# Memory keys and values swap PSUM banks in a fused decoder block, and its steps are reordered

**Trace summary.** The page is one execution under the profiler, slowest core; times in us unless marked ns, Lnnn a source line. Parts: engine busy times, 40 slices in busy tenths (PEclk is TensorE's granted clock), DMA queues, the critical chain, the costliest instruction groups (busy, mean ns, idle before and its releaser), DMA issues.

```text
span 372.6 us, 5271 instructions; the slowest of 8 cores (367.9 to 372.6 us)
## 1 busy us (share of the span) xinstructions
PE 356.2 (96%) x1896; PEld 301.4 (81%) x1896; DVE 292.0 (78%) x406; ACT 251.3 (67%) x373; POOL 50.3 (13%) x63
## 2 busy tenths in 40 slices
PE   5799999999999999999997999999999999999996
PEld 5798999999975468888887878887677888888884
DVE  0565554454587998799897897999999999999891
ACT  2648545465437478597788985863949979887870
POOL 1003141693062300001020102000001000000000
PEclk9999999999999999999999899999999999999999
DMA  6992342576999999898999985599999999999911
GB/s 143 279 294 85 116 157 74 153 214 164 260 271 293 296 293 250 237 297 225 239 251 290 311 276 154 141 321 305 270 325 362 271 358 321 285 365 310 359 74 56
DMA packets 32998, 90.78 MB, mean 244 GB/s; under 512 B 3587, under 2 KB 6828, under 8 KB 32716
## 3 DMA queue, kind: packets, MB, share of 16 engines
q1 hardware_dynamic: 30716, 85.26, 75.2%
q10 hardware_dynamic: 2256, 5.18, 5.3%
HBM read 87.80 MB, written 2.11 MB: 241 GB/s over the span
## 4 chain that ended last, share of the span: by engine, by line
PE 62%; DVE 13%; DMA 8%; ACT 6%; issue 6%; SPq 3%; POOL 1%; ACTq 0%; DVEq 0%; POOLq 0%
PE psum L654 17%; PE psum L655 17%; PE psum L656 17%; PE psum L888 5%; DMA w_landed<-in_w_in 4%; DVE w_lo L1352 3%; ACT w_hi L1137 3%; DMA row_slot<-in_x_rows 2%; PE psum L719 2%; DMA row_slot<-in_mem_rows 2%; PE psum L750 2%; SPq L939 2%; SPq L944 1%; DVE dup L1445 1%; PE psum L679 1%
## 5 line engine op out<-in xcount | busy, mean ns | idle before, releaser
L1352 DVE SCALAR_TENSOR_TENSOR w_lo<-w_landed,vecs,w_hi 128x1024 fp32r<-128x1024 f32 (+4 forms) x89 | 94.3, 1100 | 14.5 <-ACT w_hi L1137 14.3
L1137 ACT ACTIVATE w_hi<-w_landed,vecs 128x1024 fp32r<-128x1024 f32 (+4 forms) x89 | 84.5, 1002 | 10.9 <-DMA w_landed<-in_w_in 6.5
L1351 DVE TENSOR_TENSOR w_lo<-w_landed,w_hi 128x1024 fp32r<-128x1024 f32 x52 | 61.5, 1217 | 1.5 <-ACT w_hi L1137 1.1
L1137 ACT ACTIVATE w_hi<-w_landed 128x1024 fp32r<-128x1024 f32 x52 | 53.2, 1060 | 6.7 <-PE psum L656 4.2
L654 PE MATMUL psum<-w_hi,xt_slot_hi 128*128 128x384 f32 x168 | 54.5, 324 | 0.1
L655 PE MATMUL psum<-w_lo,xt_slot_hi 128*128 128x384 f32 x168 | 53.7, 320 | 0.0
L656 PE MATMUL psum<-w_hi,xt_slot_lo 128*128 128x384 f32 x168 | 53.6, 319 | 0.0
L1112 POOL TENSOR_TENSOR head_rstd<-head_ssq,minus_half 128x8 f32<-128x8 f32 (+1 forms) x12 | 19.4, 1619 | 128.4 <-DVE head_ssq L1433 128.4
L654 PE MATMUL psum<-w_hi,xt_own_hi 128*128 128x512 f32 (+3 forms) x80 | 30.7, 384 | 4.7 <-DVE w_lo L1352 4.7
L654 PEld LDWEIGHTS psum<-w_hi,xt_slot_hi 128*128 128x128 f32 x168 | 31.6, 188 | 0.7 <-issue 0.3
L655 PEld LDWEIGHTS psum<-w_lo,xt_slot_hi 128*128 128x128 f32 x168 | 31.6, 188 | 0.0
(11 more groups left out here) (246 smaller groups left out, 730.7 us busy)
## 6 DMA issues: line engine op xcount, KB each, us to landing
w_landed<-in_w_in SPq DMA_DIRECT2D x38, 512.0 KB, 6.9
w_landed<-in_w_mlp_up SPq DMA_DIRECT2D x32, 512.0 KB, 20.1
w_landed<-in_w_mlp_down SPq DMA_DIRECT2D x32, 512.0 KB, 19.8
w_landed<-in_w_mem_kv SPq DMA_DIRECT2D x8, 512.0 KB, 14.4
w_landed<-in_w_out SPq DMA_DIRECT2D x8, 512.0 KB, 11.0
w_landed<-in_w_in SPq DMA_DIRECT2D x7, 516.0 KB, 10.4
row_slot<-in_x_rows SPq DMA_DIRECT2D x7, 512.0 KB, 7.6
xt_slot_landed<-in_x_feat SPq DMA_DIRECT2D x6, 512.0 KB, 5.0
```

What stands on the lines that cost most here:

```text
L1137: copy = lambda out, src, **scale: nc.scalar.activation(out, src, ACT.Copy, **scale)
L1351: return tt(out, psum_part, hi.bitcast(F32), ALU.subtract)
L1352: return ve.scalar_tensor_tensor(out=out, in0=psum_part, scalar=scale, in1=hi.bitcast(F32), op0=ALU.mult, op1=ALU.subtract)
```

**Old kernel.**

| what | value |
|---|---|
| median of 3 runs | 375.03 us (373.99 to 376.9) |
| profiled execution, time and span of its slowest core | 374.36 us, 372.6 us |
| spans of the eight cores | 367.9 to 372.6 us |
| TensorE (PE) busy | 356.2 us, 96% |
| VectorE (DVE), ScalarE (ACT) busy | 292.0 us, 78%; 251.3 us, 67% |
| DMA | 90.78 MB, mean 244 GB/s |
| chain that ended last | PE 62%, DVE 13%, DMA 8%, ACT 6%, issue 6% |

**Reference program.**

```python
h = rmsnorm(x, g_mix)                       # x (1, 1024, 1024) f32
qa, ka, va, qf, kf, vf, fl, qm, gl = split(h @ w_in)
ya = swa_attention(rmsnorm(qa), rmsnorm(ka), va, sinks, rel_bias) @ w_o_swa   # window 128, 8 heads of 64, 2 kv heads
yf = forgetting_attention(rmsnorm(qf), rmsnorm(kf), vf, log_sigmoid(fl + b_forget)) @ w_o_fox   # causal, 8 heads of 64
mk, mv = split(rmsnorm(mem, g_mem) @ w_mem_kv)                                # 256 memory tokens
ym = memory_attention(rmsnorm(qm), rmsnorm(mk), mv) @ w_o_mem                 # 4 heads of 128
gates = sigmoid(gl + b_gate)                                                  # 3 x 1024 columns
x = x + (gates[0] * ya + gates[1] * yf + gates[2] * ym) @ w_out
x = x + square(relu(rmsnorm(x, g_mlp) @ w_mlp_up)) @ w_mlp_down               # 4096 wide
```

**Patch.**

- Memory keys are summed in banks 4 and 5, memory values in 0 and 1 (before, the other way round). The keys wait for the last forgetting head's output, the values for the third gate.
- The banks of the attention outputs 8, 9, 10 and of the branch projections change accordingly.
- In the first stage (blocks 0 and 1 of the forgetting keys and values), the products with the weights' high half wait for that half alone. For pieces 0 to 4, the products with the low half of both blocks follow behind those with the high half of both.
- Rows and small loads, and the steps from the first gate to the first MLP pieces, are reordered.

```diff
-    ("gate", 2, 0): [SPLIT, SPLIT],
-    ("gate", 2, 1): [SPLIT, ("turn", "job", J_QA), ("values", 7), ("ssq", J_QM)],
-    ("gate", 2, 2): [SPLIT, ("x_prev",)],
-    ("gate", 2, 3): [("gather", 7), ("out", 7), ("dup", J_QM), SPLIT],
-    ("gate", 2, 4): [SPLIT, ("mem", 0)],
-    ("gate", 2, 5): [SPLIT, ("mem", 1)],
-    ("gate", 2, 6): [("turn", "job", J_QM), ("turn", "oT", 1), ("sigmoid", 1), ("sigmoid", 0)],
-    ("gate", 2, 7): [("gate_out", 2), SPLIT, SPLIT],
-    ("swakv", 0): [SPLIT, ("room", "fox_k7")],
-    ("swakv", 1): [("raw", J_KA), ("ssq", J_KA), SPLIT, ("swav",)],
-    ("memk", 0): [SPLIT, ("sigmoid", 2), ("room", "gate_bias"), ("room", "raw_q")],
+    ("gate", 2, 0): [SPLIT, SPLIT, ("ssq", J_QM)],
+    ("gate", 2, 1): [("turn", "job", J_QA), SPLIT, ("values", 7)],
+    ("gate", 2, 2): [("dup", J_QM), ("out", 7), SPLIT, ("x_prev",)],
+    ("gate", 2, 3): [("mem", 0), SPLIT, ("gather", 7)],
+    ("gate", 2, 4): [SPLIT],
+    ("gate", 2, 5): [],
+    ("gate", 2, 6): [("gate_out", 2), ("room", "raw_q"), ("mem", 1)],
+    ("gate", 2, 7): [("turn", "job", J_QM), SPLIT, ("sigmoid", 0), ("sigmoid", 1)],
+    ("swakv", 0): [],
+    ("swakv", 1): [SPLIT, SPLIT, ("raw", J_KA), ("turn", "oT", 1), ("room", "fox_k7")],
+    ("memk", 0): [("ssq", J_KA), SPLIT, ("swav",)],
...
         def out_bank(s):
-            return 4 + s % 2 if s < A_SWA else {8: 0, 9: 1, 10: 4}[s]
-        WO_BANK = dict(zip(WO, (0, 5, 1, 0, 5, 4)))
+            return 4 + s % 2 if s < A_SWA else {8: 4, 9: 5, 10: 0}[s]
+        WO_BANK = dict(zip(WO, (4, 1, 5, 4, 1, 0)))
...
                         if kind == "memk" and i == 0:
                             pe.wait_ge(c_lo, 3)
+                            pe.wait_ge(outed, FOX_H)
+                        if kind == "memv" and i == 0:
                             pe.wait_ge(gate_biased, 6)
-                        if kind == "memv" and i == 0:
-                            pe.wait_ge(outed, FOX_H)
...
+                def highs(j, k):
+                    if k:
+                        pe.wait_ge(w_hi_done, splits(k))
+                    if k % 2 == 0:
+                        pe.wait_ge(x_lo, x_part(j, k // 2)[1])
+                    for i, (lo, hi) in enumerate(CUTS):
+                        if j == 0 and k == 0 and i == 0:
+                            pe.wait_ge(w_first_hi, 1)
+                        if j == 0 and k == 0 and i == 1:
+                            pe.wait_ge(w_hi_done, 1)
+                        for first, tokens in zip((True, False), own(k, xt(j))):
+                            mm(psum[:, 3 * j + i, 0:hi - lo], tokens, weights(k, lo, hi - lo)[0], start=k == 0 and first, stop=False)
+
+                def lows(j, k):
+                    for i, (lo, hi) in enumerate(CUTS):
+                        if j == 0 and k == 0 and i == 0:
+                            pe.wait_ge(w_first_lo, 1)
+                        if j == 0 and i == (k == 0):
+                            wait_split(pe, k)
+                        last = mm(psum[:, 3 * j + i, 0:hi - lo], xt(j).hi[:, k], weights(k, lo, hi - lo)[1], start=False, stop=k == KD - 1)
+                    if k == KD - 1:
+                        last.then_inc(kv_done, 1)
...
+                        if j < 2:
+
+                            together = k < 5
+                            highs(j, k)
+                            if not together:
+                                lows(j, k)
+                            elif j == 1:
+                                lows(0, k)
+                                lows(1, k)
+                            continue
```

More of the change, by code:

```diff
@@ L149 @@
     ("qm", 3): [SPLIT],
-    ("gate", 0, 0): [("raw", J_QM), SPLIT],
+    ("gate", 0, 0): [SPLIT, ("raw", J_QM)],
+    ("gate", 0, 1): [SPLIT],
+    ("gate", 0, 2): [SPLIT],
+    ("gate", 0, 3): [SPLIT, SPLIT],
+    ("gate", 0, 4): [SPLIT],
+    ("gate", 0, 5): [SPLIT],
     ("gate", 0, 6): [],
     ("gate", 0, 7): [("gate_out", 0), SPLIT],
[L153 to L156, removed]
@@ L157 @@
-    ("gate", 1, 6): [("load_mem",)],
-    ("gate", 1, 7): [("gate_out", 1), SPLIT, ("load_bias",)],
-    ("gate", 2, 0): [SPLIT, SPLIT],
-    ("gate", 2, 1): [SPLIT, ("turn", "job", J_QA), ("values", 7), ("ssq", J_QM)],
-    ("gate", 2, 2): [SPLIT, ("x_prev",)],
-    ("gate", 2, 3): [("gather", 7), ("out", 7), ("dup", J_QM), SPLIT],
-    ("gate", 2, 4): [SPLIT, ("mem", 0)],
-    ("gate", 2, 5): [SPLIT, ("mem", 1)],
-    ("gate", 2, 6): [("turn", "job", J_QM), ("turn", "oT", 1), ("sigmoid", 1), ("sigmoid", 0)],
@@ L186 @@
-    ("wo", 2, 0, 1): [("merge", 2, 0), SPLIT],
-    ("wo", 2, 1, 0): [("turn", "merged", 0), SPLIT],
-    ("wo", 2, 1, 1): [("merge", 2, 1), SPLIT],
[L189 to L196, removed]
@@ L197 @@
-    ("up", 0, 1): [("turn", "hm", 1), SPLIT],
-    ("up", 0, 2): [SPLIT, SPLIT, ("mlp_square",)],
-    ("up", 0, 3): [SPLIT, SPLIT, ("mlp_stat",)],
+    ("gate", 1, 0): [SPLIT, ("load_prev",), ("ssq", J_QA)],
+    ("gate", 1, 1): [SPLIT],
+    ("gate", 1, 2): [SPLIT],
+    ("gate", 1, 3): [SPLIT],
+    ("gate", 1, 4): [],
+    ("gate", 1, 5): [SPLIT, ("dup", J_QA), SPLIT, ("load_mem",)],
+    ("gate", 1, 6): [("gate_out", 1), ("load_bias",), SPLIT],
+    ("gate", 1, 7): [SPLIT],
+    ("gate", 2, 0): [SPLIT, SPLIT, ("ssq", J_QM)],
@@ new lines @@
+    ("memk", 0): [("ssq", J_KA), SPLIT, ("swav",)],
+    ("memk", 1): [("dup", J_KA), SPLIT, ("sigmoid", 2), SPLIT],
+    ("memk", 2): [("turn", "job", J_KA), SPLIT, ("raw", J_KM), ("bias_mask",)],
+    ("memk", 3): [("scores", 8), ("ssq", J_KM), ("raw", J_KM + 1), ("ssq", J_KM + 1)],
+    ("memv", 0): [],
+    ("memv", 1): [SPLIT, SPLIT, ("exp", 8), ("room", "raw_late"), ("dup", J_KM), ("dup", J_KM + 1), ("room", "gate_bias"), ("turn", "probs", 8), ("scores", 9), ("room", "q_hi"), SPLIT],
+    ("memv", 2): [("values", 8), SPLIT, ("exp", 9), ("turn", "job", J_KM), ("turn", "job", J_KM + 1), ("out", 8), ("room", "mem_hi")],
@@ new lines @@
+    ("memv", 3): [("turn", "probs", 9), ("memv",), ("scores", 10), ("room", "q_lo")],
+    ("wo", 1, 0, 0): [SPLIT, SPLIT, ("merge", 1, 0), ("values", 9), ("room", "mem_lo")],
+    ("wo", 1, 0, 1): [("exp", 10), ("out", 9), ("room", "probs"), ("turn", "probs", 10)],
+    ("wo", 1, 1, 0): [SPLIT, ("merge", 1, 1), SPLIT],
+    ("wo", 1, 1, 1): [("turn", "oT", 0), ("values", 10), ("room", "vm"), SPLIT],
+    ("wo", 0, 0, 0): [SPLIT, ("room", "dup"), ("out", 10)],
+    ("wo", 0, 0, 1): [("room", "pt1"), ("room", "pt0"), ("room", "swa_kv"), ("merge", 0, 0), SPLIT, ("turn", "oT", 2), SPLIT, ("merge", 0, 1)],
@@ new lines @@
+    ("wo", 0, 1, 0): [],
+    ("wo", 0, 1, 1): [("room", "merged")],
+    ("wo", 2, 0, 0): [],
+    ("wo", 2, 0, 1): [],
+    ("wo", 2, 1, 0): [SPLIT, ("merge", 2, 0), ("room", "gate2"), ("room", "o_tok"), SPLIT, ("room", "oT_fox"), ("turn", "merged", 0)],
+    ("wo", 2, 1, 1): [("merge", 2, 1), SPLIT],
+    ("wout", 0, 0): [SPLIT],
+    ("wout", 0, 1): [SPLIT, ("room", "gate0"), ("room", "oT0"), ("turn", "merged", 1)],
+    ("wout", 1, 0): [],
+    ("wout", 1, 1): [],
+    ("wout", 0, 2): [SPLIT, ("room", "oT1"), SPLIT],
@@ L200 @@
+    ("wout", 0, 3): [SPLIT, ("residual", 0), SPLIT],
+    ("wout", 1, 2): [("turn", "hm", 0), SPLIT, SPLIT, ("residual", 1)],
+    ("wout", 1, 3): [SPLIT],
+    ("up", 0, 0): [],
+    ("up", 0, 1): [SPLIT],
+    ("up", 0, 2): [("mlp_stat",), ("turn", "hm", 1), SPLIT],
+    ("up", 0, 3): [SPLIT, SPLIT, ("mlp_square",), SPLIT],
     ("up", 0, 7): [SPLIT, ("act", 0)],
@@ L233, in make_timeline @@
         tl += [("kv", 0, k), ("kv", 1, k)] + ([] if k not in (0, 2) else [("x", 0, 2 + k // 2), ("x", 1, 2 + k // 2)]) + [("split", k + 3)]
-    tl += [("rows", 0), ("rows", 1), ("bias_prep",), ("x", 2), ("rows", 2), ("kv", 0, 5), ("kv", 0, 6), ("kv", 0, 7), ("kvout", 0), ("ssq", 0)]
-    tl += [("kv", 1, 5), ("bias",), ("kv", 1, 6), ("kv", 1, 7), ("dup", 0), ("kvout", 1)]
+    tl += [("rows", 0), ("kv", 0, 5), ("kv", 0, 6), ("kv", 0, 7), ("x", 2), ("kvout", 0), ("bias_prep",), ("rows", 1), ("ssq", 0)]
+    tl += [("kv", 1, 5), ("kv", 1, 6), ("kv", 1, 7), ("rows", 2), ("dup", 0), ("kvout", 1)]
     unsplit = iter(range(SLOTS, len(PIECES)))
@@ L247, in make_timeline @@
     for j in range(2, NB):
-        beside = {0: [("turn", "job", j - 2), ("ssq", j - 1)], 2: [("rows", max(j + 1, 2 * j - 3)), ("x", j + 1)], 4: [("dup", j - 1)], 7: [("kvout", j)]}
+        beside = {0: [("turn", "job", j - 2), ("ssq", j - 1)], 2: [("x", j + 1), ("rows", max(j + 1, 2 * j - 3))], 4: [("dup", j - 1)], 7: [("kvout", j)]}
         if j in (4, 5):
@@ L252, in make_timeline @@
         if j == 2:
-            beside[0], beside[2] = [], [("turn", "job", 0), ("ssq", 1), ("rows", 3), ("x", 3)]
+            beside[0], beside[2] = [("bias",)], [("turn", "job", 0), ("ssq", 1), ("x", 3), ("rows", 3)]
         if j == NB - 1:
@@ L778, in use @@
                                 m = [half[:, k, t * P:(t + 1) * P] for half in (mem_t.hi, mem_t.lo)]
```

(19 more changed lines are left out.)

**Predicted.** The prediction took TensorE, busy 96% of the span, to bound the kernel. It summed 3.5 + 1.0 - 1.0 + 0.3 = 3.8 us, from 375.0 to 371.2 us, range 368.0 to 374.3.

**Effect.** The kernel now needs 0.8% less time.

With the change the kernel takes 371.76 us (median of 20 runs) against 374.44 us beside it. The ratio is 0.992, 95% interval 0.9899 to 0.9941: 0.8% or 3.0 us faster by the ratio.

The account below looks back on a forecast made before the run.

Parts of the forecast that it names:

- pause and slow clock leave the path: 3.5 us: Memory keys: waiting in banks 4 and 5 for the last forgetting head removes the 1.94 us gate wait and slow matmuls.
- The clock term: Memory keys, 203.40 to 207.58 us: eleven matmuls take 4.18 us instead of 2.6, so the slow clock costs 1.6 us.
- The reordered steps might take back 0.3 us: Up to 265 us: reordered steps and freed places might take back some small TensorE pauses, 0.3 us.
- Only 1.0 us is gained: First stage: high products stop waiting for low halves; the last piece still sets the end, so 1.0 us is gained.
- The loss that was forecast, 1.0 us for splits that aren't ready: After 202 us: an earlier TensorE meets ScalarE and VectorE splits that are not ready, losing 1.0 us of the gain.

Follow-up runs that it names:

- two kernels timed beside it: Kernel after with memory key and value banks exchanged back: 368.95 us; kernel after with ScalarE copying memory queries before the first gate's split: 369.35 us.

**Why the time was right and the reason for it mostly wrong.**

**The main cause.** The gain comes in two about equal parts, and the exchange of PSUM banks is in neither. With only the steps from the third gate to the first MLP pieces in the new order the kernel took 0.9956 of the time before (372.9 against 374.55 us). With only the first stage and the first loads changed it took 0.9958 (373.29 against 374.55 us). Together that is 0.991, and the whole change measured 0.992. With only the banks exchanged it took 1.000 of the time before (372.91 against 372.89 us). The steps of the first two gates were not timed alone; by the median of the eight cores' timelines they lose 1.4 us before the first forgetting score and gain 1.2 us behind it.

**The time.** Forecast were 371.2 us, 368.0 to 374.3, with 0.45 for "within 1%" and 0.49 for "faster by over 1%"; measured were 371.76 us, 0.8% faster. So "within 1%" came, to which the forecast gave slightly less than to "faster by over 1%". That the sum was so near is luck: its largest term, 3.5 us for the banks, brought nothing that the times show, and the steps counted at 0.3 us brought 1.6 us.

**The step that failed: "pause and slow clock leave the path: 3.5 us".** The prediction took the memory keys' wait for the third gate, 1.94 us, and 1.6 us of slow clock behind it, as time on the path that the new banks set free. The wait did go, and the time stayed the same: the interval of the banks alone, 0.998 to 1.002, allows 0.7 us either way. With the banks alone, the 1.2 us wait for the gate on core 0 became a wait of 1.1 us for VectorE's copy of the window keys, 36 matmuls further on. VectorE and ScalarE set the time of both; TensorE's dependence on the gate was only the first place where it ran into them. The chain of waits of the slowest core before had said so: from 202 to 242 us it ran almost wholly through ScalarE, VectorE and GpSimd. The prediction read that, and took off 1.0 us for it where it should have taken nearly all.

**The clock term had the right size for too few cores.** It was read from the slowest core (5), where the matmuls behind the pause started 0.43 us apart and not 0.235. Only one more core paid it. Cores 5 and 7 had paused for 1.94 and 1.96 us, and their granted clock was 0.83 from 200 to 210 us. The other six had paused for 1.17 to 1.22 us and kept 1.00. From memory keys to window scores cores 5 and 7 took 13.8 us, and cores 0, 2, 4 and 6, which waited for at most 0.25 us more there, 11.8 to 12.0. Of that difference 0.4 us is another short wait and 1.6 the clock, as the prediction had it. Core 1 took 13.8 us too, at full clock, mostly because it waited for VectorE's copy of the window keys:

```profile
202.36 0.47 PE L654 MATMUL psum<-w_hi,mem_t_hi 128*128 128x512 f32 x1 [1.21 <-DVE gates L1566]
212.30 0.63 PE L888 MATMUL psum<-ident,dup 128*128 128x128 f32 x4 [1.33 <-DVE dup L1441]
```

So on six of eight cores there was at most the pause of 1.2 us to gain, and not 3.5. The Trainium skill (TensorE: Matmul & The Clock Gate, "What's actually happening") says that the engine runs at one of two rates, 1.2 or 2.4 GHz; this trace agrees, with a granted clock of 0.50 on core 5 from 204 to 207 us and 1.00 from 208 to 210.

**"The reordered steps might take back 0.3 us" was far too small.** They brought 1.6 us by the run with the late steps alone (374.55 x 0.0044). The distances between TensorE's first matmuls of each kind show where: 1.03 us up to the memory keys, since VectorE reads the third gate before the remainders of the memory and not behind them; 0.98 us to the memory score and 0.81 to the second projection, where two pauses of 0.8 and 0.9 us before softmax transposes (`ACT probs`) went; 0.77 us before the MLP. Against it stand 0.89 us more before the window scores, 0.67 in front of `w_out` and 0.18 in two other stretches. The net of these is 1.9 us, near the measured 1.6 (0.7 to 2.5 by the interval). A diff that only permutes steps was priced as noise, while each of its lines says what ScalarE or VectorE does first.

**"Only 1.0 us is gained" at the start** came out near in size: the start alone gave 0.42%, 1.6 us, with an interval from 0.8 to 2.3 us, and its first query product was 0.8 us earlier in the median. The cause given for it, high products that don't wait for low halves, is borne out on the mean core. With those products back in the old order and the rest as after, the mean span of the cores was 366.4 us. In two kernels timed beside it that had the high products first and were alike up to the first query product, it was 365.2 and 365.1 us, and that product came 1.1 and 1.4 us earlier. The time of the slowest core does not show it clearly (369.72 against 368.95 and 369.35 us). What the later load of the first token rows and the later steps that use them bring was not separated.

**The loss that was forecast, 1.0 us for splits that aren't ready,** did not come: in the kernel after no matmul between 200 and 275 us waits for a split by more than 0.15 us, on any core. New waits came elsewhere. The first is at the first gate: ScalarE takes the split of a piece ahead of copying out the memory queries, and that piece hasn't landed. The first forgetting score then starts 3.33 us behind the first gate product and not 1.94, and on the slowest core 6.85. With the two steps exchanged again it is 1.94, but 0.9 of the 1.4 us comes back as a pause before the first softmax transposes.

**The other new wait,** 0.6 to 1.8 us before the window scores, lies behind ScalarE's third sigmoid and a table load. ScalarE's timeline of the kernel after, core 0:

```profile
213.61 1.05 ACT L1364 ACTIVATE gates<-gates 128x1024 f32<-128x1024 f32 x1
214.68 1.28 ACT L1366 ACT_TABLE_LOAD   x1
...
216.09 1.32 ACT L1174 ACTIVATE w_hi<-w_landed,vecs 128x512 fp32r<-128x512 f32 x2
217.31 0.81 ACT L1174 ACTIVATE swa_k<-psum,vecs 128x256 fp32r<-128x256 f32 x2
```

VectorE's timeline there, which had nothing to do until ScalarE's split came:

```profile
217.44 1.41 DVE L1389 SCALAR_TENSOR_TENSOR w_lo<-w_landed,vecs,w_hi 128x512 fp32r<-128x512 f32 x2 [1.54 <-ACT w_hi L1174]
218.89 0.89 DVE L1389 SCALAR_TENSOR_TENSOR swa_k<-psum,vecs,swa_k 64x256 fp32r<-64x256 f32 x2
```

The window scores need both halves of `swa_k`. ScalarE ends the high half at 218.1 and VectorE the low half at 219.78, and they start at 219.88. No run here took the table load from this place, so its share is argued from the order, not shown. The Trainium skill (ScalarE: Activation LUTs, "What ACT_TABLE_LOAD costs") gives about 1283 ns for the load itself; the trace agrees, with 1.28 us.

**What to carry to other kernels.**

When an engine that is nearly always busy waits for a slower chain, removing one of its waits is worth little or nothing if the next wait hangs on the same chain: look for the next thing it needs from that engine, and ask whether that comes sooner too. Where every engine walks one list of steps, the order in which the slower engine does them is the change to price, line by line. Test a change of several parts by doing each part alone; the part in the title may be the one that does nothing. And read a wait on all cores before you price it: the slowest core's 3.5 us was 1.2 us on six of eight.

**What was not expected of the hardware.**

- A split placed ahead of a copy out of PSUM ties that copy to a transfer. On the eight cores of one execution the same pair of steps left from 2.97 to 6.85 us between the first gate product and the first score, as their weights landed sooner or later.
- A pause of one length has different prices on different cores. In the kernel after, cores 0, 3, 4 and 7 paused for 1.73 to 1.77 us before the window scores. Core 3 took 18.97 us for the next stretch where the other seven took 17.38, and its granted clock was 0.50 from 216 to 218 us. On core 0 the window scores followed at full spacing (0.11 to 0.12 us between starts), and cores 0, 4 and 7 kept a granted clock of 1.00 from 215 to 235 us.
